# Hybrid attention and expert layer: head outputs computed transposed by head pairs, probabilities normalised on GpSimd, one output projection moved into the head loop

### What is the reference?

```python
S, D = 256, 1024                       # one sequence, float32
h = rms_norm(x, attn_norm_g)
q_lat, kv_lat, k_pe, mq, mk, mv = split(h @ w_in)
# MLA: 8 heads, q and k of width 96, v of width 64, causal
o_a = softmax(mask(q_a @ k_a.T * 96 ** -0.5)) @ v_a
# MoBA: 8 heads of width 64; with 256 positions there is one block, so it is causal too
o_b = softmax(mask(q_b @ k_b.T * 64 ** -0.5)) @ v_b
mixed = concatenate([rms_norm(o_a, out_norm_mla_g), rms_norm(o_b, out_norm_moba_g)])
x = x + mixed @ w_out                  # 1024 x 1024
h2 = rms_norm(x, ffn_norm_g)
x = x + moe(h2)                        # 32 experts, top 1 group of 4, top 2 experts in it
# one expert: (silu(h2 @ w_gate) * (h2 @ w_up)) @ w_down, 1024 x 256, 1024 x 256, 256 x 1024
```

### What does the change do?

The loop runs over eight pairs of heads.

- For a MoBA pair the four score matmuls are ordered so that the two heads, on input rows 0 to 63 and 64 to 127, alternate.
- In the value product v (128 x 64) is now the stationary operand and the turned probabilities move, 256 and 128 columns. The outputs of the two heads of a pair land on partitions 0 to 63 and 64 to 127 of one bank, already transposed, so the turns of the outputs are gone. w_out and the gains are loaded in the matching layout.
- VectorE takes the reciprocal of the row sums head by head, and GpSimd multiplies the exponentials by it ahead of their turn. VectorE copies each pair's output with the gain; ScalarE squares it, GpSimd adds the squares, and four matmuls against a column of ones sum them over the partitions.
- Three of the four MoBA halves of the output projection stand in the loop at pairs 6, 7 and 8, and VectorE copies their result out of PSUM to add it to x later.

```diff
+            def normalise(h):                          # GpSimd
+                pool.wait_ge(s["inverse_ready"], h + 1)
+                for t in range(NT):
+                    ap = p_sb[:, h % 4, t * P:(2 * t + 1) * P]
+                    ins = pool.tensor_scalar(ap, ap, rsum[:, t, h:h + 1], None, ALU.mult)
+                ins.then_inc(s["p_ready"], 1)
+            def add_square(m):
...
+                pool.tensor_tensor(total, total, o_square[:, m % 2, :], ALU.add).then_inc(s["sum_done"], 1)
+            for j in range(PAIRS + 3):
+                if j < PAIRS:
+                    normalise(2 * j)
+                    normalise(2 * j + 1)
+                if j >= 3 and (j - 3) % 4:
+                    add_square(j - 3)
...
+            def scores(j):                             # TensorE
+                h0 = 2 * j
+                if j:
+                    pe_.wait_ge(s["max_ready"], h0 - 1)
...
+                if h0 < H:
+                    order = ((0, 0), (1, 0), (0, 1), (1, 1))
...
+                else:
+                    order = ((0, 0), (0, 1), (1, 0), (1, 1))
...
             def turn(h):
-                pe_.wait_ge(s["exp_done"], h + 1)
+                pe_.wait_ge(s["p_ready"], h + 1)
...
-                pe_.matmul(o[0], pT_sb[:, h % 3, 0:P], v[0], start=True, stop=True)
-                pe_.matmul(o[1], pT_sb[:, h % 3, P:2 * P], v[0], start=True, stop=False)
-                pe_.matmul(o[1], pT_sb[:, h % 3, 2 * P:3 * P], v[1], start=False, stop=True).then_inc(s["pv_done"], 1)
...
+                o = B[4 + m % 2]
+                for t in range(NT):
+                    for e in range(2):
+                        h = 2 * m + e
+                        v = mv[:, t, DH * h:DH * h + DH] if m < 4 else kva[:, t, P * (h - H) + NOPE:P * (h - H) + P]
+                        ins = pe_.matmul(o[DH * e:DH * e + DH, t * P:S], v, pT_sb[:, h % 4, t * S:S + t * P],
+                                         start=(t == 0), stop=(t == 1), skip_group_check=True)
...
+            for j in range(PAIRS + 2):
+                turns = TURNS_IN[j] if j < len(TURNS_IN) else ()
+                if j < PAIRS:
+                    scores(j)
+                if turns:
+                    head_turn(turns[0])
+                if j < len(V_SLICES):
+                    for part in V_SLICES[j]:
+                        project(3, *part)
+                if j == 2:
+                    turn(2)
+                    turn(3)
+                if j >= 2:
+                    values(j - 2)
+                if len(turns) > 1:
+                    head_turn(turns[1])
+                if j != 2 and 1 <= j <= PAIRS:
+                    turn(2 * j - 2)
+                    turn(2 * j - 1)
+                if j == 6:
+                    project_out(1, 0, 0, 7)
+                if j == 7:
+                    pe_.wait_ge(s["raw_evac"], 1)
+                    project_out(1, 0, 1, 7)
+                if j == 8:
+                    pe_.wait_ge(s["max_ready"], 2 * H)
+                    project_out(1, 1, 0, 1)
...
+            for j in range(PAIRS + 2):                 # VectorE
+                if j < PAIRS:
+                    mask_max(2 * j)
+                    mask_max(2 * j + 1)
+                if j in (1, 5):
+                    head_turned(dve, TURNS_IN[j][0])
+                if j < PAIRS:
+                    inverse(2 * j)
...
+                if j >= 2:
+                    mixed(j - 2)
+                if j != 2 and j < PAIRS:
+                    inverse(2 * j + 1)
...
+                if j != 2 and 1 <= j <= PAIRS:
+                    head_pT(dve, 2 * j - 2)
+                if j in (6, 7):
+                    raw_evac(j - 6, 7)
```

More of the change, by code:

```diff
@@ L138, in layer @@
         s_sb = wup[:, 0:9 * P].rearrange("p (b n) -> p b n", b=3)
-        pT_sb = wup[:, 9 * P:18 * P].rearrange("p (b n) -> p b n", b=3)
+        pT_sb = zone[:, 2 * H * QK + 9 * P:2 * H * QK + 21 * P].rearrange("p (b n) -> p b n", b=4)
         p_sb = sq.rearrange("p b n -> p (b n)").rearrange("p (b n) -> p b n", b=4)
@@ L192, in layer @@
         gneg, eneg, gnum, gsum, eexp, wden = [rt[:, 188 + 2 * n:190 + 2 * n] for n in range(6)]
-        junk = swp
+        swp_flat = swp.rearrange("p b n -> p (b n)")
+        square_sum, o_square = [swp_flat[:, n * 2 * S:(n + 1) * 2 * S].rearrange("p (b s) -> p b s", b=2) for n in range(2)]
+        raw_out = xn_flat.rearrange("p (t n) -> p t n", t=NT)
         x_flat = x_sb[:, :, :].rearrange("p t n -> p (t n)")
@@ L215, in layer @@
             lift_done raw2_ready mv_ready sq_done red_done rt_done swap_done heads_ready headT_done headT_act headT_dve
-            score_done max_ready exp_done pT_done pT_even pT_odd pv_done o_ready o_rt oT_done mixT_ready
+            score_done max_ready exp_done pT_done pT_even pT_odd pv_done o_rt mixT_ready
             outp_done x1b_ready x1_ready x1_rt hT_done h2T_ready logit_done hn_ready lg_ready r_exp r_max rank_in rank_done totals_done acc_ready gate_in
@@ L219, in layer @@
             down_done y_dve y_act back_ready scat_done weight_ready nb_ready ovk_ready ovt_done ov_ready y_out
-            act_sq hot_half back_half y_stored dve_step act_step pool_step""".split()
+            p_ready inverse_ready o_squared sum_done ssq_done raw_evac hot_half back_half y_stored dve_step act_step pool_step""".split()
         s = {n: sem(n) for n in names}
@@ L298, in head_turned, with sums @@
             copy(dst, B[bank][0:dst.shape[0], :].rearrange("p (h s) -> p h s", h=4)).then_inc(s[("headT_act", "headT_dve")[n % 2]], 1)
+        PAIRS = H
+        TURNS_IN = ((4,), (5,), (6, 7), (8, 9), (10,), (11,))
+        def sums(m):
+            return m - m // 4
         def head_pT(eng, h):
             eng.wait_ge(s["pT_done"], h + 1)
-            if h >= 3:
-                eng.wait_ge(s["pv_done"], h - 2)
+            if h >= 4:
+                eng.wait_ge(s["pv_done"], 2 * (h // 2) - 2)
             copy = eng.copy if h % 2 else eng.tensor_copy
-            copy(pT_sb[:, h % 3, :], B[2 + h % 2][:, 0:3 * P]).then_inc(s[("pT_even", "pT_odd")[h % 2]], 1)
+            copy(pT_sb[:, h % 4, :], B[2 + h % 2][:, 0:3 * P]).then_inc(s[("pT_even", "pT_odd")[h % 2]], 1)
         block = ctx.enter_context(nc.Block())
@@ L332, in _ @@
             for g in range(2):
-                sp.dma_start(w_out[:, 4 * g:4 * g + 4, :], a["w_out"][0, 512 * g:512 * g + 512, :].rearrange("(p k) n -> p k n", k=4)).then_inc(s["wout_in"], 16)
-            for dst, src in ((go[:, 0:4], a["out_norm_mla_g"][0].rearrange("(p k) -> p k", k=4)),
-                             (go[:, 4:8], a["out_norm_moba_g"][0].rearrange("(p k) -> p k", k=4)),
+                sp.dma_start(w_out[:, 4 * g:4 * g + 4, :], a["w_out"][0, 512 * g:512 * g + 512, :].rearrange("(k p) n -> p k n", k=4)).then_inc(s["wout_in"], 16)
+            for dst, src in ((go[:, :], a["out_gains"]),
                              (gf[:, :], a["ffn_norm_g"][0].rearrange("(p k) -> p k", k=KT)),
@@ L469, in _ @@
                                        tc_a[:, 1, t, 0:NOPE].unsqueeze(1).to_broadcast([P, H, NOPE]), ALU.mult).then_inc(s["swap_done"], 1)
+            def normalise(h):
[5 more added lines that the diff above has]
+            def add_square(m):
+                pool.wait_ge(s["o_squared"], m + 1)
+                if m % 4 > 1:
+                    pool.wait_ge(s["sum_done"], sums(m) - 1)
+                total = square_sum[:, m // 4, :]
+                pool.tensor_tensor(total, total, o_square[:, m % 2, :], ALU.add).then_inc(s["sum_done"], 1)
[5 more added lines that the diff above has]
+                    add_square(j - 3)
             pool.wait_ge(s["headT_done"], len(TURNS))
@@ L578, in moba_v @@
                 projected(mv[:, t, :], B[4 + t][:, :], t).then_inc(s["mv_ready"], 1)
-            def group_squares(g):
-                for t in range(NT):
[L583 to L607, removed]
+            def exponential(i):
+                scale = (DH if i < H else QK) ** -0.5
+                act.wait_ge(s["max_ready"], i + 1)
+                if i >= 4:
+                    act.wait_ge(s["pT_done"], i - 3)
+                for t in range(NT):
+                    ins = act.activation(p_sb[:, i % 4, t * P:(2 * t + 1) * P], s_sb[:, i % 3, t * P:(2 * t + 1) * P],
+                                         ACT.Exp, bias=nmx[:, i, t:t + 1], scale=scale, accum_out=rsum[:, t, i:i + 1])
+                ins.then_inc(s["exp_done"], 1)
@@ new lines, in squared @@
+            def squared(m):
+                act.wait_ge(s["mixT_ready"], m + 1)
+                if m % 4 and m >= 2 and (m - 2) % 4:
+                    act.wait_ge(s["sum_done"], sums(m - 2))
+                dst = o_square[:, m % 2, :] if m % 4 else square_sum[:, m // 4, :]
+                act.activation(dst, B[4 + m % 2][:, 0:S], ACT.Square, scale=512 ** -0.5).then_inc(s["o_squared"], 1)
+            for j in range(PAIRS + 2):
+                if j < PAIRS:
+                    exponential(2 * j)
```

(176 more changed lines are left out.)

### What did one profiled run look like?

How to read it: one execution, slowest core, us unless ns; L and a number is a source line. 1 busy time by engine, 2 the same in 40 slices (tenths; PEclk the granted TensorE clock), 3 DMA queues, 4 the chain that set the end, 5 groups by cost and what they waited for, 6 DMA issues and landing times.

```text
span 370.2 us, 6195 instructions
## 1 busy us (share of the span) xinstructions
PE 342.4 (92%) x2296; PEld 199.4 (54%) x2296; DVE 142.3 (38%) x411; ACT 109.4 (30%) x291; POOL 34.8 (9%) x79
## 2 busy tenths in 40 slices
PE   8999999999999999999999999895897897598794
PEld 7444455569864465756565464642363363263561
DVE  3003757846732355247435251341151152133113
ACT  4006264646740134042231322211221121122220
POOL 0062765105100000000000000000000000000000
PEclk9999999999999999999999999997699799899998
DMA  7899400039559847489999999999999999999933
GB/s 298 326 416 437 162 1 1 3 118 423 157 177 419 313 144 312 127 311 398 416 358 413 423 413 419 415 420 417 422 413 419 418 421 414 417 421 420 413 148 117
DMA packets 26053, 117.31 MB, mean 317 GB/s; under 512 B 5808, under 2 KB 6320, under 8 KB 17584
## 3 DMA queue, kind: packets, MB, share of 16 engines
q1 hardware_dynamic: 25600, 116.81, 78.8%
q10 hardware_dynamic: 432, 0.22, 0.2%
HBM read 115.97 MB, written 1.05 MB: 316 GB/s over the span
## 4 chain that ended last, share of the span: by engine, by line
PE 63%; DMA 25%; SPq 4%; ACT 2%; DVE 2%; POOL 2%; issue 1%; DVEq 0%; POOLq 0%; ACTq 0%
DMA ring<-in_w_up 24%; PE bank L946 10%; PE bank L839 7%; PE bank L706 6%; PE bank L977 5%; PE bank L900 4%; PE bank L956 4%; PE bank L988 4%; PE bank L713 4%; PE bank L784 3%; PE bank L687 2%; SPq L274 2%; PE bank L877 2%; DMA ring<-in_w_in 2%; PE bank L737 1%; PE bank L792 1%
## 5 line engine op out<-in xcount | busy, mean ns | idle before, releaser
L946 PE MATMUL bank<-ring,x_sb 128*32 128x512 f32 x464 | 61.2, 649 | 16.6 <-DMA ring<-in_w_up 16.6
L1338 DVE COPY zone<-bank 32x256 f32<-32x256 f32 x64 | 26.7, 417 | 77.7 <-PE bank L977 77.2
L656 ACT COPY zone<-bank 128x512 f32<-128x512 f32 x32 | 18.7, 585 | 82.4 <-PE bank L946 80.7
L956 PEld LDWEIGHTS bank<-const,zone 128*128 128x128 f32 x256 | 31.8, 192 | 14.7 <-ACT zone L656 9.4
L977 PE MATMUL bank<-ring,zone 128*32 128x256 f32 x480 | 34.3, 407 | 1.7 <-DVE zone L1331 1.7
L956 PE MATMUL bank<-const,zone 128*128 128x32 f32 x256 | 33.2, 274 | 2.1 <-ACT zone L656 2.1
L946 PEld LDWEIGHTS bank<-ring,x_sb 128*32 128x32 f32 x464 | 13.2, 114 | 39.1 <-issue 18.9
L647 ACT COPY zone<-bank 32x256 f32<-32x256 f32 x64 | 23.3, 364 | 33.7 <-PE bank L977 33.4
L900 PE MATMUL bank<-zone,actT 128*128 128x128 f32 x256 | 32.4, 280 | 0.0
L900 PEld LDWEIGHTS bank<-zone,actT 128*128 128x128 f32 x256 | 29.8, 192 | 3.3 <-ACT zone L656 1.6
L988 PE MATMUL bank<-zone 128*128 128x512 f32 x64 | 29.5, 604 | 0.0
(11 more groups left out here) (217 smaller groups left out, 376.5 us busy)
## 6 DMA issues: line engine op xcount, KB each, us to landing
ring<-in_w_up SPq DMA_DIRECT2D x30, 1024.0 KB, 19.8
ring<-in_w_down SPq DMA_DIRECT2D x30, 1024.0 KB, 18.4
ring<-in_w_gate SPq DMA_DIRECT2D x29, 1024.0 KB, 17.8
ring<-in_w_in SPq DMA_DIRECT2D x8, 512.0 KB, 12.2
ring<-in_w_out SPq DMA_DIRECT2D x2, 2048.0 KB, 18.8
ring<-in_w_in SPq DMA_DIRECT2D x8, 464.0 KB, 8.1
x_sb<-in_x SPq DMA_DIRECT2D x2, 512.0 KB, 4.2
zone<-in_w_gate SPq DMA_DIRECT2D x1, 1024.0 KB, 4.8
```

Source lines behind the costliest of these rows:

```text
L656: act.copy(u_sb, B[5][:, :]).then_inc(s["u_ready"], 1)
L946: ins = pe_.matmul(B[5][C * j:C * j + C, :].rearrange("p (g n) -> p g n", g=2), xg[:, k, C * i:C * i + C], weights[:, k, :, :], start=(k < ...
L956: ins = pe_.matmul(B[6][:, C * c:C * c + C], u_sb[:, P * c:P * c + P], const[:, CS:CS + C], start=True, stop=True)
L1338: ins = dve.tensor_copy(y_sb[C * i:C * i + C, 256 * q:256 * q + 256], B[7][C * q:C * q + C, 0:256])
```

### What were the times without the change?

| what | value |
|---|---|
| measured time | 374.23 us, median of 3 (374.11 to 375.57) |
| the profiled execution | 372.06 us, span 370.2 us, mean granted clock 0.968 |
| TensorE busy over the span | 342.4 us (92%) |
| VectorE, ScalarE, GpSimd busy | 142.3, 109.4, 34.8 us |
| DMA | 117.31 MB, 317 GB/s mean |

### Did it help?

The kernel now needs 0.62% less time.

The changed kernel took 372.65 us (median of 20, 370.26 to 373.67) against 374.57 us for the kernel before (median of 20). The ratio is 0.9938, 95% interval 0.9922 to 0.9955: a gain of 0.6%, some 2.3 us (the medians differ by 1.9), where 6.2 were forecast. The time lies inside the range that was given and close to its upper end, and the gain is less than half of the forecast one. A later repeat gave 0.9961 (0.994 to 0.9983).

What follows compares the result with a forecast made beforehand. TensorE's work was taken to bound attention and output projection: nearly 10 us less work, about 4 us lost to VectorE's pace, net about 6, so 374.2 - 6.2 = 368.0 us, with 363.5 to 373.0 holding it 8 times in 10.

Steps and rivals of the forecast that it cites:

- TensorE bounds the attention, and its work shrinks: Attention and output projection, 62 to 134 us: TensorE busy almost without a gap, its work falling by nearly 10 us.
- the values: Value products in the attention: 10.7 us over 16 heads become 0.7 us a pair, 5.6 in all, 5 saved.
- The MoBA scores: MoBA scores in the attention: two heads on different rows overlap, 6.8 us becomes about 3.3, 3.5 saved.
- The output turns: Attention outputs: sixteen turns at 0.11 us on TensorE go, 1.7 us saved.
- the products with ones: Added TensorE products against ones: a cost of about 0.5 us.
- about 4 us of waiting at pairs 3 to 5: Pair loop: pairs 3 to 5 go at VectorE's pace and lose about 4 us; projection halves hide the rest.
- the strongest way to the other side: Pair chain stalls another 1 us each, 64-row scores don't overlap (3.5 us), gaps lower TensorE's clock: 377 us; slower 0.07.
- 2.8 us of TensorE's work under 4 to 4.5 of VectorE's: A pair without projections: TensorE needs about 2.8 us, VectorE some 4 to 4.5 us with its waits.
- Time saved before the experts reaches the end: Router, first experts and weight-load ring are released by TensorE's work, so microseconds saved before 134 us reach the end undiminished.

### Why was the prediction partly wrong?

**TensorE bounds the attention, and its work shrinks: right, the size a little high.** Nearly 10 us were forecast, and about 7.6 came. From the first scores to the last output product before, 71.9 us passed with 0.2 idle; after, 72.5 us with 5.2 idle and 3.2 lost to the clock, so 64.1 us of work against 71.7. By terms, from the starts of the groups in the timelines: the values fell from 10.3 to 6.5 us, 3.8 where 5 were forecast (0.80 us a pair came where 0.7 was assumed, and the kernel before had spent 10.3 and not 10.7). The MoBA scores fell by 8 x 0.85 - 4 x 0.85 = 3.4 us, as forecast. The output turns went, 1.8 us, and the products with ones cost 0.8 instead of 0.5. Some 0.3 us each was lost in the turns of the probabilities (5.8 to 6.2) and in the output projection (27.5 to 27.9). The Trainium skill, "TensorEngine Tiling (Array Packing)", "When to Use Tiling", states twofold row tiling for a contraction of 64, and for a moving operand 64 wide a swap of the operands with column tiling; by that rule, the trace agrees for the scores (one pair in the time of one head), and nearly for the values: a pair took 0.80 us, where 384 columns of one head take 0.71 in the scores of an MLA head, but against the kernel before they fell by a factor of 1.6 only, and not 2.

**Waits: the step that failed.** The prediction placed about 4 us of waiting at pairs 3 to 5, at VectorE's steady pace, and kept its stall with a lowered clock for the strongest way to the other side. Its terms also add up to a gain of 5.7 us (9.7 of work less 4 of waits) and not 6.2. The pairs with MLA heads in fact keep TensorE nearly full: 2.0 us are idle after 86 us, in waits of 1.22, 0.58 and 0.23. One pair there takes 3.4 us (89.28 to 92.64), all of it TensorE's work, and the next 4.1 with 0.58 idle for VectorE. Counted had been 2.8 us of TensorE's work under 4 to 4.5 of VectorE's: the turns of the MLA heads, 0.5 us a pair, were left out, and VectorE hardly limits the pace. What the prediction did not look at is the beginning. VectorE is still busy with the head norms until 68.5 us, and with only two heads' scores that may be made ahead of the first maximum TensorE runs out of work at 66.7 us and waits 2.94 us for the first maximum. Then it gets half clock: scores 1.65 instead of 0.85 us, a turn 1.04 instead of 0.57, four projection steps 5.33 instead of 3.44, 3.2 us together.

**The main cause of the small gain** is this stall at the start of the pair loop with the half clock behind it, 2.94 + 3.2 = 6.1 us, which with the other idle time used up the 7.6 us of saved work: the output projection ends at 134.28 us against 134.00. The wait put alone into the kernel before raised its time by 5.9 us (ratio 1.0174). Taking the stall away by moving four projection steps ahead of it kept the clock at 1.00, ended the projection at 130.65 us and brought the ratio to 0.9887 instead of 0.9938. That recovered 3.6 us of the 6.1 at the projection; some 2 us returned as waits of the pair chain, for GpSimd's normalising (0.67) and ScalarE's copy of v (1.19). So the gain without the stall is 1.1%, about 4.2 us, which still falls short of the forecast.

**The clock.** Its granted value was 0.60 from 69.7 to 77.6 us after the idle stretch, and 1.00 at the same place once the gap was filled with dummy products. The Trainium skill, "TensorE: Matmul & The Clock Gate", "What's actually happening", says that throttled is the default state and that activity releases it; by that rule, the trace agrees.

**Time saved before the experts reaches the end: borne out in the traces, in the times only for the large shifts.** With the wait added the projection ended 5.4 us later, the last weight load that TensorE waits for came 6.0 us later (329.96 against 323.98), and the time rose by 5.9. With the steps moved, the projection ended 3.6 us earlier than in the changed kernel, that load came 4.0 us earlier (321.28 against 325.32), and the time fell by about 1.9 (0.9938 to 0.9887), an estimate with an uncertainty of about as much. With the gap filled by dummy products, projection and load came 1.7 and 1.9 us earlier, and no gain was measured in the time (0.9959, against 0.9938 and 0.9961 unfilled).

**Open.** The timed runs show a gain of 1.5 to 2.3 us, though the traces have the projection end no earlier. So this gain is not shown to come from the work saved before the experts, and that the time fell inside the forecast range is in part luck. From the end of the projection to VectorE's last copy of the output the traces need 231.0 and 232.8 us (before) and 233.7 and 233.2 us (after). The 2.7 us between the first traces are two pieces. The last load that TensorE waits for comes 1.1 us later after the projection (191.0 us instead of 190.0); the cause is not shown. From there to the last copy it is 42.7 us instead of 41.0, and this is a stretch at half clock: 41.0 us was measured where there was none (first trace of before, gap filled), 42.6 to 42.7 in both traces of the changed kernel, in the second of the kernel before and with the wait added, 43.6 with the steps moved. Such a stretch is there in one execution of a kernel and missing in another, which is worth 1.6 us in a single trace. Both traces of before (372.06 and 373.63 us) are faster than the medians of their kernel, 374.6 and 375.2. Where the usual execution of the kernel before loses its further 2 us was not seen in any trace.

### What carries over to other kernels?

When a loop is regrouped into larger units, count how many units can be issued before the first result of a slower engine is needed, and put that against when this engine is free at the start of the loop, and not only against its pace in the middle. A stall on TensorE is priced with the work that follows it at half clock: here 2.9 us idle cost another 3.2. Independent work, such as the projection steps here, belongs ahead of the first such wait; where it stands later it fills nothing and runs at half clock.

### What did the runs show of the hardware that was not expected?

- An idle stretch of 2.94 us, and one of 2.96 in the repeat, was followed by about 7 us at half clock, while 2.8 us of dummy products in the same gap kept the clock at 1.00. A longer gap, 3.76 us, in the kernel before cost less half clock (two projection steps, 1.6 us) than the shorter one did (3.2 us).
- Scores of two heads on rows 0 to 63 and 64 to 127, issued alternately into two banks, took 0.85 us, the time of one head.
- The same kernel had its clock lowered in the last experts in one trace and not in another: 3.67 against 2.05 us for sixteen equal instructions.
